# Input projection of a decoder layer: the first column group as eight plain block products, and earlier loads

### What is the reference?

```python
mod = jax.nn.silu(c) @ w_ada[layer] + b_ada[layer]
sh_m, sc_m, gt_m, sh_f, sc_f, gt_f = jnp.split(mod, 6, axis=-1)
h = _rmsnorm(x, g_pre_mix[layer]) * (1.0 + sc_m[:, None]) + sh_m[:, None]
proj = h @ w_in          # (2048 x 1024) @ (1024 x 4864), float32
# then pooling, windowed attention, gates, output projection, residual, mixture of experts
```

### Which lines change?

The first group uses eight plain products of R11, R12, R21 and R22 with the raw weight blocks (one more than before), ordered so that R11's and R21's come first, and the turns of the tokens' second block stand between them; ScalarE takes the four finished banks without sums. The T blocks are made after that and are first used by group 1. The eight modulation chunks have a buffer each (some of them in tensors that are used later), the x tiles are issued after the third chunk instead of the fourth, and ScalarE scales six of the first eight x tiles. R21's high part moves to VectorE. The turned-token groups are 2 to 5 (before 1 to 4), and `make_t` writes its sums over the pieces it read, in two sets of buffers. The 32 column sums of the rest of the modulation stand between the products of group 17, and not in one run ahead of it. The raw later weights are loaded one group earlier than they are cut. The diff, cut to its core:

```diff
-    X_FIRST = 3
-    TURNED_FIRST, T_FIRST, ADA_FIRST, ROW_GROUP, CUT_FIRST, ZERO_FIRST, POOL_FIRST, QK_GROUP = 1, 6, 9, 17, 20, 21, 22, 32
+    X_FIRST = 2
+    TURNED_FIRST, T_FIRST, ADA_FIRST, ROW_GROUP, CUT_FIRST, ZERO_FIRST, POOL_FIRST, QK_GROUP = 2, 7, 9, 17, 20, 21, 22, 32
...
-    FIRST_ORDER = (0, 2, 1, 3, 4, 5, 6)
-    TURN_BANK = (1, 2, 3, 4, 5, 6, 0, 7, 1, 2, 3, 4, 5, 6, 7, 1)
-    FREED_BY = {8: 0, 9: 1, 10: 2, 11: 3, 12: 4, 13: 5, 14: 7, 15: 8}
+
+
+    PLAIN = ((0, R11, 0, True, False), (1, R11, 2, True, False), (2, R21, 0, False, True), (3, R21, 2, False, True),
+             (0, R12, 4, True, False), (1, R12, 3, True, False), (2, R22, 4, False, True), (3, R22, 3, False, True))
+    SLOT_FREE, C11_AT, C21_AT, C12_AT, C22_AT = (4, 5, 6, 7), 2, 3, 6, 7
+    TURN_BANK = (1, 2, 3, 4, 5, 6, 0, 7, 1, 5, 6, 7, 3, 4, 1, 5)
+    FREED_BY = {8: 0, 9: 4, 10: 5, 11: 7, 12: 2, 13: 3, 14: 8, 15: 9}
+    BY_ACT = (1, 3, 9, 11, 13, 15)
...
+        chunk = [ada[:, 0, :], ada[:, 1, :], ada[:, 2, :], w_rest[:, 0:2 * D], w_rest[:, ds(2 * D, 2 * D)], first_qk[:, 0, :],
+                 first_qk[:, 1, :], out[:, 0, :]]
...
-        piece_in = lambda b: w_rest[:, ds(b * BLK, BLK)]
-        piece_out = lambda b: w_rest[:, ds(2 * D + b * BLK, BLK)]
-        PIECES, MADE = (R11, R21, R12, R22), (T1, T2, T3, T4)
+
+        piece = lambda kk, b: w_rest[:, ds(kk % 2 * 2 * D + b * BLK, BLK)]
+        PIECES, MADE = (R11, R21, R12, R22), (T1, T4, T3, T2)
...
+                    if kk >= 2:
+                        sp.wait_ge(t_stored, 64 * (kk - 1))
                     for b, v in enumerate(PIECES):
-                        sp.dma_start(piece_in(b), half_vars[v, kk]).then_inc(t_loaded, 16)
+                        sp.dma_start(piece(kk, b), half_vars[v, kk]).then_inc(t_loaded[kk % 2], 16)
...
-                    if k >= RING:
-                        sp.wait_ge(chunk_used, k - RING + 1)
-                    sp.dma_start(ada[:, k % RING, :], ada_in[:, k, 0:COLS]).then_inc(chunk_loaded[k % RING], 16)
+                    sp.dma_start(chunk[k], ada_in[:, k, 0:COLS]).then_inc(chunk_loaded[k], 16)
...
+                        sp.wait_ge(rest_used, KD + 1)
+                        load_stage(0)
+                        load_stage(1)
                         sp.wait_ge(rest_summed, 1)
-                        for i in range(4):
-                            load_stage(i)
+                        load_stage(2)
+                        load_stage(3)
                     if g == ROW_GROUP + 1:
                         sp.wait_ge(final_ready, 1)
                         sp.dma_start(mod_dram.rearrange("o (r p) -> (o r) p", p=P), mod_rows).then_inc(mod_stored, 16)
                     if g == PAIRS - 1:
                         for i in range(4, NP):
                             load_stage(i)
-                    for n in later_of(g):
+                    if g == CUT_FIRST - 1:
+                        sp.wait_ge(r_ready[T4], 2)
+                    for n in later_of(g + 1):
...
+                for t in range(4):
+                    scale_x(t)
                 evict(1)
                 evict(3)
-                act.wait_ge(by_dve, 2)
-                act.wait_ge(by_act, 2)
+                all_evicted(act, range(4))
                 right_high(R11, early_block[R11])
-                evict(5)
-                evict(7)
-                for i in range(4):
-                    left_high(0, i)
-                act.wait_ge(by_dve, 4)
-                act.wait_ge(by_act, 4)
-                right_high(R21, early_block[R21])
+                plain_left_high(0)
+                plain_left_high(1)
                 for t in range(4, KD):
                     mean_square(t)
-                take_t(0)
+                for n in range(2, 4):
+                    plain_left_high(n)
+                act.wait_ge(l_hi_ready, 4)
+                act.sem_inc(l_hi_ready, NP - 4)
+                scale_x(4)
+                scale_x(5)
                 for step in (9, 11, 13, 15):
...
-                left_high(0, 4)
-                act.wait_ge(by_dve, 8)
-                act.wait_ge(by_act, 8)
+                all_evicted(act, range(12))
+                right_high(R12, early_block[R12])
+                all_evicted(act, range(16))
+                right_high(R22, early_block[R22])
+                plain_take(C11_AT, 0, 0, 0, c11_taken)
+                plain_take(C21_AT, 2, 1, 0, c21_taken)
                 act.wait_ge(blocks_ready, 3)
                 right_high(T2, early_block[T2])
-                take_c11(0)
+                left_high(1, 0)
+                left_high(1, 1)
                 right_high(T3, early_block[T3])
+                left_high(1, 2)
+                plain_take(C12_AT, 4, 0, 1, w_taken)
+                left_high(1, 3)
+                plain_take(C22_AT, 3, 1, 1, z_taken)
+                act.wait_ge(c11_taken, 1)
+                act.wait_ge(c21_taken, 1)
+                act.wait_ge(w_taken, 1)
+                act.wait_ge(z_taken, 1)
+                act.sem_inc(tile_ready, 1)
+                act.sem_inc(t_taken, 1)
+                right_high(T1, early_block[T1])
                 act.wait_ge(blocks_ready, 4)
+                take_t(1)
+                left_high(1, 4)
...
+                def multiply_plain(n):
+                    slot, right, bank, first, last = PLAIN[n]
+                    pe.wait_ge(l_ready, slot + 1)
+                    pe.wait_ge(r_ready[right], 1)
+                    for k in range(HK):
+                        pe.matmul(psum[:, bank, :], l_hi[:, slot, k, :], v_hi(right)[:, k, :], start=(k == 0 and first), stop=False)
+                        pe.matmul(psum[:, bank, :], l_hi[:, slot, k, :], v_lo(right)[:, k, :], start=False, stop=False)
+                        mm = pe.matmul(psum[:, bank, :], l_lo[:, slot, k, :], v_hi(right)[:, k, :], start=False,
+                                       stop=(k == HK - 1 and last))
+                    if n != 1:
+                        mm.then_inc(multiplied, 1)
...
-                multiply(0, 0, True)
-                for step in range(8, 12):
+                all_evicted(pe, (2, 6))
+                multiply_plain(0)
+                multiply_plain(1)
+                for step in range(8, 16):
                     turn(step)
-                multiply(0, 2, True)
-                for step in range(12, 16):
-                    turn(step)
-                for i in FIRST_ORDER[2:]:
-                    multiply(0, i, True)
+                multiply_plain(2)
+                multiply_plain(3)
+                all_evicted(pe, (13,))
+                multiply_plain(4)
+                all_evicted(pe, (12,))
+                for n in range(5, 8):
+                    multiply_plain(n)
+                group(1, 1)
...
-                pe.wait_ge(rest_used, KD + 1)
-                for n in range(4 * KD):
-                    mm = pe.matmul(rest_sums[:, n:n + 1], acc[:, ds(n * P, P)], ones[:, :], start=True, stop=True)
-                mm.then_inc(rest_summed, 1)
-                group(ROW_GROUP)
-                pe.wait_ge(mod_ready, 4)
-                pe.transpose(final_rows, mod_final[:, :], ident[:, :]).then_inc(final_turned, 1)
-                with pe.Fori(ROW_GROUP + 1, PAIRS) as g:
-                    group(g)
-                group(PAIRS, True)
+                per = -(-4 * KD // (NP - 1))
+                for i in range(NP):
+                    multiply(ROW_GROUP, i)
+                    if i == 0:
+                        pe.wait_ge(rest_used, KD + 1)
+                    for n in range(per * i, min(per * (i + 1), 4 * KD)):
+                        mm = pe.matmul(rest_sums[:, n:n + 1], acc[:, ds(n * P, P)], ones[:, :], start=True, stop=True)
+                        if n == 4 * KD - 1:
+                            mm.then_inc(rest_summed, 1)
+                assert PAIRS == ROW_GROUP + 2
+                for i in range(NP):
+                    multiply(ROW_GROUP + 1, i)
+                    if i == 1:
+                        pe.wait_ge(mod_ready, 4)
+                        pe.transpose(final_rows, mod_final[:, :], ident[:, :]).then_inc(final_turned, 1)
...
-                    scale_x(t)
...
-                evict(4)
-                evict(6)
-                left_sums(0)
+                for step in range(4, 8):
+                    evict(step)
                 right_low(R11, early_block[R11], 0)
-                right_low(R21, early_block[R21], 0)
+                dve.wait_ge(by_dve, evicted_by(7))
+                dve.tensor_copy(v_hi(R21), early_block[R21]).then_inc(v_hi_ready[R21], 1)
                 for t in range(4, KD):
                     reciprocal(t)
-                    scale_x(t)
+                scale_x(6)
+                scale_x(7)
+                right_low(R21, early_block[R21], 0)
...
+                right_low(R12, early_block[R12], 0)
+                right_low(R22, early_block[R22], 0)
```

(136 more changed lines are left out.)

44 lines of the change are left out of this document (15 added, 29 removed).

### What did one profiled run look like?

How to read it: one execution, slowest core, us unless ns; L and a number is a source line. 1 busy time by engine, 2 the same in 40 slices (tenths; PEclk the granted TensorE clock), 3 DMA queues, 4 the chain that set the end, 5 groups by cost and what they waited for, 6 DMA issues and landing times. The chain is left out here.

```text
span 2443.2 us, 40525 instructions
## 1 busy us (share of the span) xinstructions
PE 2250.8 (92%) x13011; PEld 1927.1 (79%) x13012; DVE 1503.8 (62%) x1987; ACT 1186.1 (49%) x1977; POOL 775.6 (32%) x602
## 2 busy tenths in 40 slices
PE   2799999999999989989989976989999999999995
PEld 2687888787778878867778865988999999999992
DVE  7655765445673368857724457886866385646645
ACT  3442322433333246754432215886866485756745
POOL 1444565465566431000045522211212121122120
PEclk8899999899999999999999987999999999999998
DMA  6256666558776254458865437999998497878987
GB/s 241 93 184 206 223 206 224 191 184 271 241 262 240 108 195 168 140 192 283 255 204 164 139 117 240 354 354 292 354 312 285 121 352 242 271 238 255 289 268 292
DMA packets 360910, 565.04 MB, mean 231 GB/s; under 512 B 49680, under 2 KB 265344, under 8 KB 356352
## 3 DMA queue, kind: packets, MB, share of 16 engines
q1 hardware_dynamic: 338224, 481.77, 57.8%
q0 software_dynamic: 18000, 65.54, 10.4%
q10 hardware_dynamic: 4608, 16.78, 1.7%
HBM read 421.18 MB, written 142.82 MB: 231 GB/s over the span
## 5 line engine op out<-in xcount | busy, mean ns | idle before, releaser
L599 PE MATMUL proj_psum<-proj_v,proj_l_hi 128*128 128x512 f32 x1064 | 427.5, 402 | 46.1 <-DVE proj_v L720 20.7
L2241 PE MATMUL moe_p_gu<-moe_hi_gu,moe_xT_hi 128*128 128x256 f32 x1504 | 427.0, 284 | 1.5 <-DVE moe_xT_lo L2403 1.5
L2242 PE MATMUL moe_p_gu<-moe_lo_gu,moe_xT_hi 128*128 128x256 f32 x1504 | 422.7, 281 | 0.0
L602 PE MATMUL proj_psum<-proj_v,proj_l_lo 128*128 128x512 f32 x1064 | 422.7, 397 | 0.0
L2243 PE MATMUL moe_p_gu<-moe_hi_gu,moe_xT_lo 128*128 128x256 f32 x1504 | 422.7, 281 | 0.0
L601 PE MATMUL proj_psum<-proj_v,proj_l_hi 128*128 128x512 f32 x1064 | 421.9, 397 | 0.0
L2151 DVE TENSOR_TENSOR moe_lo_gu<-raw_gu,moe_hi_gu 128x1024 fp32r<-128x1024 f32 x256 | 302.9, 1223 | 45.6 <-ACT moe_hi_gu L2145 45.6
L2241 PEld LDWEIGHTS moe_p_gu<-moe_hi_gu,moe_xT_hi 128*128 128x128 f32 x1504 | 284.7, 189 | 3.8 <-issue 1.9
L2242 PEld LDWEIGHTS moe_p_gu<-moe_lo_gu,moe_xT_hi 128*128 128x128 f32 x1504 | 284.9, 189 | 2.1
L2243 PEld LDWEIGHTS moe_p_gu<-moe_hi_gu,moe_xT_lo 128*128 128x128 f32 x1504 | 284.7, 189 | 0.0
L599 PEld LDWEIGHTS proj_psum<-proj_v,proj_l_hi 128*128 128x128 f32 x1064 | 203.4, 191 | 97.8 <-issue 31.9
(11 more groups left out here) (347 smaller groups left out, 4292.0 us busy)
## 6 DMA issues: line engine op xcount, KB each, us to landing
raw_gu<-in_w_exp_gate SPq DMA_DIRECT2D x256, 256.0 KB, 6.1
raw_gu<-in_w_exp_up SPq DMA_DIRECT2D x256, 256.0 KB, 7.2
raw_d<-in_w_exp_down SPq DMA_DIRECT2D x128, 512.0 KB, 10.2
proj_raw<-in_w_in SPq DMA_DIRECT2D x38, 1024.0 KB, 7.4
projected<-proj_out SPq DMA_DIRECT2D x76, 512.0 KB, 3.6
proj_w_rest<-in_w_ada SPq DMA_DIRECT2D x8, 2048.0 KB, 10.1
y_sum<-proj_w_rest SPq DMA_DIRECT2D x20, 512.0 KB, 3.6
proj_ada<-in_w_ada SPq DMA_DIRECT2D x8, 1024.0 KB, 6.3
```

What stands on the lines that cost most here:

```text
L599: pe.matmul(bank, l_hi[:, slot, k, :], v_hi(i)[:, k, :], start=(k == 0 and not again), stop=False, skip_group_check=again)
L602: mm = pe.matmul(bank, l_lo[:, slot, k, :], v_hi(i)[:, k, :], start=False, stop=(k == HK - 1), skip_group_check=again)
L2241: pe.matmul(bank, x_hi, w_hi, start=first, stop=False)
L2242: pe.matmul(bank, x_hi, w_lo, start=False, stop=False)
```

### What were the times without the change?

| what | value |
|---|---|
| time, median of 3 runs | 2448.61 us (2446.75 to 2457.27) |
| profiled execution: its time | 2444.88 us |
| profiled execution: span | 2443.2 us |
| TensorE (PE) busy | 2250.8 us, 92% |
| VectorE (DVE) busy | 1503.8 us, 62% |
| ScalarE (ACT) busy | 1186.1 us, 49% |
| GpSimd (POOL) busy | 775.6 us, 32% |
| granted TensorE clock, mean | 0.967 |
| DMA | 565.04 MB, mean 231 GB/s |

### Did it help?

The kernel now needs 0.91% less time.

The changed kernel takes 2430.69 us (median of 6 runs, 2424.42 to 2435.21) beside 2450.24 us before (6 runs): ratio 0.9909, 95% interval 0.9886 to 0.9932, so 0.0091 x 2450.24 = 22 us less; the two medians differ by 19.6 us. The profiled execution took 2434.15 us. The forecast was 2417 us, with 31 us to gain.

The account below looks back on a forecast made before the run. TensorE was taken to bound the projection, whose end starts the attention. Gains of 15 (start), 10 (loads), 4 (column sums) and 2 (block sums), 31 us in all, gave 2417 us, range 2402 to 2433.

Parts of the forecast that it names:

- the start: Groups 0 and 1 of the projection: plain products fill TensorE's 13.5 us idle time for T2; 15 us gained.
- what sets group 1: Group 1: VectorE's sums and cuts set it, T2 at 82, T4 at 89, T1 at 92 us; end near 100 us.
- 12 more matmuls (2.7 us): Group 0: 96 plain matmuls, needing no sums, fill the idle hole; group 0 ends near 80 us.
- The column sums: Projection, 400 to 500 us: 31 matmuls (7.1 us) missing; spreading the sums among the products returns 4 us.
- The block sums in place: Block sums written in place may add 2 us of gain.
- The loads a group ahead: Projection, 600 to 760 us: loading raw weights a group earlier gives back 10 of 13.7 us.
- the way to the other side: VectorE and ScalarE deliver T blocks too late for group 1 to gain, later waits only change releaser: 2449 us.

### Why was the prediction right in direction and 9 us too large?

The forecast was a sum of four terms, 31 us; the kernel became 22 us faster by the ratio of 0.9909 (19.6 us by the medians, 2450.24 and 2430.69 us). The time lies in the stated range, near its slow end, and faster was right, but two of the four terms failed and a third was half of what was measured. Below, a group is one of the projection's 38 block products, and to cut a block is to split it into a high and a low part.

**The main cause of the gain is the start; the step that forecast it was right, except for what sets group 1.** The forecast said that plain products, which need no sum of token blocks, would fill the time in which TensorE waited for T2 (a sum of token blocks, made and cut by VectorE), for 15 us. The gain at the end of group 5 is 16.9 us, and the 13.5 us in which TensorE waited for T2 are gone. T2 itself is ready about 2 us earlier only; what counts is that TensorE has all eight products behind it by then. With TensorE made to wait for T2's sum before the third plain product, and all else as changed, group 1 ended 10.4 us later and the kernel took 2441.66 us, ratio 0.9954: half of the gain gone with one wait. As the forecast had it, 12 more matmuls (2.7 us) cost nothing when they run in time that was idle: the first group ended at 76.4 us, T2's cut at 78.6 us.

What is left of the gain at the start was not taken apart by a run; the first product begins 2.3 us earlier (49.0 us, 51.3 us before), which the forecast had counted as nothing. It had also let VectorE's sums and cuts set group 1, with its end near 100 us. The end came at 101.1 us, but TensorE waited only once in that group, 3.3 us, for GpSimd's low part of the first weights. T4 and T1, two more of VectorE's sums, were cut by 91.0 and 94.3 us (89 and 92 us forecast), 1.5 and 0.9 us before their products began, so they held nobody by a small margin. That the time of the end fits is in part luck, and so is the size of this term: the forecast took 116 us for the same end in the kernel before, where the trace has 119.6 us.

**The column sums were right in kind and too small: 4 us forecast, 8 measured.** The forecast counted 31 missing matmuls (7.1 us) from 400 to 500 us of the kernel before and took a part of them. The count mixed two kinds: 64 of the 402 records are the one-column sums themselves, so 336 products stood there, 97 fewer than the 433 of a full stretch, some 22 us. With the change 66 are still missing: group 17 takes 23.4 us, 4.2 us more than a group without sums, and group 18 is as long as before (28.6 us, 28.7 us before). So the 4 us were taken from a count that did not hold the cost. The run of one-column matmuls took 11.5 us before, at a clock that fell to 0.50, and the products behind it began at that clock. Put back into the changed kernel, the run made group 17 8.3 us longer (31.7 us, 23.4 us with the sums between the products); the end of the projection moved by 6.6 us.

**The block sums in place failed: +2 us forecast, -6.0 measured in groups 6 to 12.** The forecast gave no row of the profile for this term; it looked at the buffers and not at the order of VectorE. The change moved the block sums a group later, to groups 7 and 8, while the fill of the modulation's accumulator stayed at the end of group 8. There VectorE now makes two block sums, evicts three banks, fills 128 x 4096 elements (3.5 us), and only then takes u2, the sum that frees a bank for TensorE's next product. TensorE idles 5.1 us for it and falls in clock (0.79 from 260 to 270 us). In the kernel before, the same fill stood behind one block sum and held nobody. With the fill taken away and nothing else, group 12 ended 7.2 us earlier and the kernel took 2425.03 us (ratio 0.9884).

**The loads a group ahead failed: 10 us forecast, nothing measured.** The step read ScalarE's wait of 44.8 us for raw weights as the cause of TensorE's idle time behind it. Nearly all of that wait was slack, and what held TensorE in groups 22 to 30 was VectorE's window sums. With the loads ahead ScalarE's wait goes, and TensorE idles 10.9 us for VectorE, which makes these sums in the same groups. With the loads put back the nine groups took 190.4 us, with the loads ahead 191.4 us, and TensorE idled 11.2 us for GpSimd in place of VectorE. With the window sums cut down to copies they took 176.4 us, without any wait of TensorE; with copies and late loads 178.3 us and 4.5 us of waits, although ScalarE still waited 34.6 us for the same weights. So the window sums cost 12 to 15 us with either order of loads, while with the loads ahead the nine groups took 1.0 us more beside the sums and 1.9 us less beside the copies. The forecast had named this very case as the way to the other side (the later waits only change their releaser), and gave it too little weight in the sum.

**What hid in the profile.** VectorE's instructions grew while ScalarE's wait went: a window sum of 128 x 1039 took 1.24 us with late loads and 1.64 us with the loads ahead, and VectorE's busy time in the nine groups rose from 120.0 to 132.9 us for the same work. With the loads ahead GpSimd's cuts are no longer held back by ScalarE, and more of its work falls on the window sums. With late loads, every window sum of about a thousand columns that had no GpSimd instruction beside it took 1.22 to 1.26 us, and those of 1.4 us or more all lay beside one, though some beside one took only 1.2 us. The Trainium skill (GPSIMD Engine Reference, section 1, Specifications) says that GpSimd shares its SBUF interfaces with VectorE and contends with VectorE instructions that have two SBUF inputs. The trace agrees so far: these window sums, with two such inputs, grew by a third, and the evictions that read one input from PSUM hardly changed (0.96 to 0.99 us). That the overlap is the cause was argued and not isolated by a run.

**The sum, as measured:** 16.9 (start) - 6.0 (groups 6 to 12) + 7.8 (group 17) + 2.2 (groups 22 to 30, none of it by the loads; its cause stays open) + 2.6 (the last seven groups, a difference of pace that the change doesn't explain) and -1.1 in between make the 22.3 us at the projection's end. That the total fell inside the range is in part luck: terms missed to both sides, and 4.8 us of the gain (2.2 + 2.6) belong to no step of the forecast. In every kernel that was timed the gain at the projection's end and that of the whole agree within 3 us: 11.7 us lost at the projection's end with the wait for T2 put back, and 0.0045 x 2451.82 = 11 us by the ratios; 7.5 us won without the fill, and 0.0025 x 2451.82 = 6 us; the widest apart, 6.6 us lost with the column sums in one run, and 0.0015 x 2451.82 = 4 us.

### What carries over to other kernels?

Where an engine waits for operands that must first be combined, look for products that need only the raw operands, even if that costs more products: in idle time they are free. Before crediting the removal of a wait, ask what else the engine that limits the stretch (here TensorE) would wait for in it; a wait of 44.8 us on ScalarE was worth nothing, because it was slack and VectorE's work held TensorE. When matmuls are counted to find lost time, keep their shapes apart: 64 one-column records hid as many missing products. When work is moved by a group, read what the engine now has in that group from its first to its last instruction: a fill of 3.5 us that was harmless cost 7 us behind two block sums.

### What did the runs show of the hardware?

TensorE was busy in the profile's sense through the run of one-column matmuls (6.00 of 6.00 us) and was granted half its clock there all the same (0.50, so 1.2 GHz); matmuls of 512 columns began at that clock before it rose.

Without any wait TensorE ran at two paces with a granted clock of 1.00: 19.60 us or 19.23 us a group of 84 matmuls (0.2333 or 0.2289 us each). The kernel before held 19.60 us in its last seven groups and 19.23 us in groups 20 and 21, the changed kernel 19.23 us in its last seven, and the run with copies and late loads had both within the projection. What chooses the pace stays open; it is worth 0.37 us a group.

The attention, the same code in all, took 186.5 us in the profile of before and 190.2 to 201.3 us in the seven profiles of the changed kernel and its variants, at a lower granted clock in places. The times don't show such a loss (the ratios follow the projection), and the one profile of before was of an execution faster than its timed runs, so it isn't put down to the change; what sets it is open.
